# A per-layer gate projected from the residual before its norm factor is known, with the factor multiplied in at the read-out

## The edit

The gate's projection reads `xT * g_ple` without the norm factor. DVE writes these products right behind the adds of the experts' sum, which go by banks (channels 0 to 511 for both tiles, then 512 to 1023) instead of by tiles. The two sums of squares run inside the first gate tile, behind its chunks 4 and 6. At the read-out DVE computes the reciprocal of the root and multiplies the projection in PSUM with it into `mT`; ACT applies the sigmoid there. The gate's `tile_norm` calls are gone.

```diff
@@ PE
             first_projection(range(6, DT))
-            plain_sums(PLE)
-            plain_sums(PLE + 1)
-            one_tile("ple0", hsrc, 0, 4, ready=h_ready, at=DT)
+            pe.wait_ge(x_ready, 6)
+            one_tile("ple0", hsrc, 0, 4, ready=h_ready, at=DT,
+                     between=[(4, lambda: plain_sums(PLE)), (6, lambda: plain_sums(PLE + 1))])
+            pe.wait_ge(S["rt_tile"], PLE + 2)
@@ ACT
+            def first_squares(tt):
+                for b in range(2):
+                    act.wait_ge(x_ready, 4 + 2 * b + tt + 1)
+                    act.activation(of_tile(mT, b, tt), of_tile(xT, b, tt), ACT.Square).then_inc(S["sq_tile"], 1)
+
...
             def tile_gates(tt):
-                if tt:
-                    used_through(act, "ple0", 8)
-                else:
-                    act.wait_ge(S["tile_done"], 1)
                 for b in range(2):
-                    act.activation(of_tile(mT, b, tt), ps[:, 4 + 2 * tt + b, :].rearrange("p (c t) -> p c t", c=4),
-                                   ACT.Sigmoid).then_inc(S["gate_ready"], 1)
+                    act.wait_ge(S["gate_in"], 2 * tt + b + 1)
+                    act.activation(of_tile(mT, b, tt), of_tile(mT, b, tt), ACT.Sigmoid).then_inc(S["gate_ready"], 1)
 
             act.activation(rt[:, 15:16], eps[:, 0:1], ACT.Sqrt)
-            tile_squares(mT, 0, 4)
-            tile_squares(mT, 1, 4)
+            first_squares(0)
+            first_squares(1)
             tile_root(PLE)
             tile_root(PLE + 1)
@@ DVE
-            for tt in range(TT):
-                for b in range(2):
+            def gained_x(cs, tt):
+                for c in cs:
+                    here = slice(tt * P, (tt + 1) * P)
+                    dve.tensor_scalar(tile(hT, c)[:, here], tile(xT, c)[:, here], col("g_ple", c), None, ALU.mult)\
+                        .then_inc(h_ready, 1)
+
+            for b in range(2):
+                for tt in range(TT):
                     dve.tensor_tensor(of_tile(xT, b, tt), wide_tile(G_OUT, b, tt), of_tile(xT, b, tt), ALU.add)\
                         .then_inc(x_ready, 1)
+                dve.wait_ge(x_ready, 4 + 2 * b + 1)
+                gained_x(range(4 * b, 4 * b + 4), 0)
+            dve.wait_ge(x_ready, 8)
+            gained_x(range(DT), 1)
...
             def gated_embed(tt):
+                dve.wait_ge(S["rt_tile"], PLE + tt + 1)
+                at = slice(T + tt * P, T + (tt + 1) * P)
+                link(dve.reciprocal(rs[:, at], rs[:, tt * P:(tt + 1) * P]))
+                if tt:
+                    used_through(dve, "ple0", 8)
+                else:
+                    dve.wait_ge(S["tile_done"], 1)
+                for b in range(2):
+                    dve.tensor_tensor(of_tile(mT, b, tt), ps[:, 4 + 2 * tt + b, :].rearrange("p (c t) -> p c t", c=4),
+                                      rs[:, at].unsqueeze(1).broadcast_to((P, 4, P)), ALU.mult).then_inc(S["gate_in"], 1)
                 for b in range(2):
                     dve.wait_ge(S["gate_ready"], 2 * tt + b + 1)
                     m = of_tile(mT, b, tt)
                     link(dve.tensor_tensor(m, wide_tile(0, b, tt), m, ALU.mult))
                     dve.tensor_tensor(of_tile(xT, b, tt), m, of_tile(xT, b, tt), ALU.add).then_inc(x_ready, 1)
-
-            for tt in range(TT):
-                tile_norm(PLE + tt, lambda c: col("g_ple", c))
```

More of the change, by code:

```diff
@@ L249, in program @@
             "ytok_ready taken gu_copied_act gu_copied_dve turned gates_ready gates_turned gates_copied mixed "
-            "gate_ready conv_ready yg_ready lam_in lam_exp ri_ready lru_exp lru_e lru_sqrt gated_ready "
+            "gate_in gate_ready conv_ready yg_ready lam_in lam_exp ri_ready lru_exp lru_e lru_sqrt gated_ready "
             "pq_ready scores_kept tok_ready idx_ready cv_ready cv_exp dots_ready gelu_ready coef_ready "
```

## The program it belongs to

```python
def rmsnorm(x, g):
    y = x * lax.rsqrt(jnp.mean(x * x, axis=-1, keepdims=True) + NORM_EPS)
    return y * g

# first block, DEPTH = 1, x: (1, 256, 1024)
x = x + moe(rmsnorm(x, g_ffn[i]), ...)                       # 32 experts, top 4
gate = jax.nn.sigmoid(jnp.einsum('bsd,de->bse', rmsnorm(x, g_ple[i]), w_ple_gate[i]))
x = x + jnp.einsum('bsp,pd->bsd', p[i], w_ple_proj[i]) * gate
return rmsnorm(x, g_final)
# second block
hn = rms_norm(h, norm_mix[0])
h = h + rglru_block(hn, ...)     # a_w_in, conv, gates, softplus(-lambda), scan, a_w_out
```

## Where the time went without the edit

| | |
|---|---|
| time, median of 3 runs | 2740.02 us (2736.17 to 2744.99) |
| the profiled execution | 2737.11 us, span 2735.0 us |
| busy, share of the span | PE 92%, DVE 50%, ACT 23%, POOL 18% |
| stage of the experts | to about 1083 us |
| gate tiles, input projections of the recurrence | about 1087 to 1188 us |
| stage with row gathers from DRAM | from about 1227 us |

### Its profile

How to read it: one execution, slowest core, us unless ns; L and a number is a source line. 1 busy time by engine, 2 the same in 40 slices (tenths; PEclk the granted TensorE clock), 3 DMA queues, 4 the chain that set the end, 5 groups by cost and what they waited for, 6 DMA issues and landing times.

```text
span 2735.0 us, 30447 instructions
## 1 busy us (share of the span) xinstructions
PE 2507.5 (92%) x10712; PEld 1286.7 (47%) x10712; DVE 1371.6 (50%) x3805; ACT 626.5 (23%) x1464; POOL 494.9 (18%) x534
## 2 busy tenths in 40 slices
PE   9899999999999999998987789989899899788786
PEld 6744444444444444995643334436344446333332
DVE  2412222222212212757667776775675775678753
ACT  0300110001100101232222242332332432332212
POOL 1000000000000000003333332332332332334340
PEclk9989999999999999998999999999999999999999
DMA  7679999999999997449999999999999999999994
GB/s 250 261 318 409 429 428 428 429 429 429 427 429 429 429 428 306 170 170 404 421 420 421 421 419 378 419 420 418 419 418 417 408 388 417 407 393 421 421 422 203
DMA packets 135687, 1058.04 MB, mean 387 GB/s; under 512 B 15744, under 2 KB 16168, under 8 KB 45472
## 3 DMA queue, kind: packets, MB, share of 16 engines
q0 software_dynamic: 75104, 540.07, 48.1%
q1 hardware_dynamic: 60480, 516.70, 45.7%
HBM read 1055.64 MB, written 2.63 MB: 387 GB/s over the span
## 4 chain that ended last, share of the span: by engine, by line
PE 54%; DMA 27%; DVE 14%; ACT 3%; issue 2%; SPq 0%; DVEq 0%; POOL 0%; POOLq 0%
PE ps L745 16%; DMA big<-in_uv,small 15%; PE ps L1215 14%; DMA big<-in_w_gate_up 11%; DVE big L2140 5%; PE ps L735 4%; PE ps L899 4%; PE ps L1168 2%; PE ps L1012 2%; PE ps L1028 1%; PE ps L781 1%; PE ps L595 1%; PE ps L667 1%; ACT small L1639 1%; PE ps L763 1%
## 5 line engine op out<-in xcount | busy, mean ns | idle before, releaser
L1215 PE MATMUL ps<-big,small 128*128 128x512 f32 x2048 | 979.5, 626 | 180.5 <-ACT small L1639 180.1
L2306 POOL DMA_INDIRECT big<-in_uv,small x512 | 484.4, 946 | 2147.3 <-DVE small L2120 1178.3
L1215 PEld LDWEIGHTS ps<-big,small 128*128 128x128 f32 x2048 | 393.3, 199 | 704.5 <-issue 435.0
L2140 DVE SCALAR_TENSOR_TENSOR big<-big,ps 128x1024 f32<-128x1024 f32 x512 | 612.3, 1217 | 219.0 <-DMA big<-in_uv,small 218.8
L745 PE MATMUL ps<-big 128*64 128x512 f32 x3072 | 701.2, 600 | 10.7 <-DMA big<-in_w_gate_up 7.0
L745 PEld LDWEIGHTS ps<-big 128*64 128x64 f32 x3072 | 205.5, 137 | 396.3 <-issue 357.6
L1639 ACT ACTIVATE small<-con,small 128x128 f32<-128x128 f32 x512 | 177.6, 394 | 319.7 <-DVE small L2169 267.2
L1878 DVE COPY big<-ps 128x512 f32<-128x512 f32 x32 | 22.1, 691 | 417.3 <-PE ps L745 417.3
L1864 DVE TENSOR_TENSOR big<-ps,big 128x256 f32<-128x256 f32 x64 | 27.2, 425 | 283.5 <-PE ps L763 283.5
L1634 ACT ACTIVATE small<-small 128x2 f32<-128x2 f32 x224 | 45.7, 204 | 485.0 <-DVE big L2140 484.5
L899 PEld LDWEIGHTS ps<-hT,ring 128*128 128x128 f32 x1152 | 134.4, 194 | 15.0 <-issue 10.8
(11 more groups left out here) (331 smaller groups left out, 1989.5 us busy)
## 6 DMA issues: line engine op xcount, KB each, us to landing
big<-in_w_gate_up SPq DMA_DIRECT2D x128, 2048.0 KB, 20.9
big<-in_w_down SPq DMA_DIRECT2D x64, 2048.0 KB, 22.4
ring<-in_peer_w_q SPq DMA_DIRECT2D x48, 512.0 KB
ring<-in_w_kv SPq DMA_DIRECT2D x22, 512.0 KB
ring<-in_w_in SPq DMA_DIRECT2D x16, 512.0 KB
ring<-in_a_w_in SPq DMA_DIRECT2D x16, 512.0 KB
big<-in_uv,small POOLq DMA_INDIRECT x512
ring<-in_ple_w_gate SPq DMA_DIRECT2D x16, 512.0 KB
```

The source lines that it names most:

```text
L1215: last = pe.matmul(ps[:, out_bank(f) + z, :], diagonal(k), rows(k)[:, D + z * BANK:D + (z + 1) * BANK], start=(k % PHASE == 0), stop=((k + ...
L2140: ins = dve.scalar_tensor_tensor(r, r, 1.0, tok, op0=ALU.mult, op1=ALU.mult, accum_out=dots[:, k % PICKS:k % PICKS + 1])
L2306: pool.indirect_dma_start(out=rows(k), out_offset=None, in_=io[f"uv{n // UNITS}"], in_offset=bass.IndirectOffsetOnAxis(ap=rows_at[:, at:at ...
```

## Forecast, written ahead of the run

TensorE was taken to bound the kernel where the change acts. A new wait of 3.7 us less 0.1 us saved gave 3.6 us, 0.13%, slower: 2743.6 us, range 2738 to 2750 us.

## Timing with the edit

New time over old: 1.0023, so close to no change.

| | before | after |
|---|---|---|
| median of 20 runs | 2739.9 us (2731.93 to 2747.82) | 2744.83 us (2738.7 to 2757.02) |
| ratio, 95% interval | | 1.0023 [1.0014, 1.0032] |
| span of the profiled execution | 2735.0 us | 2740.2 us |

The change is a small loss, inside the band of 0.3% and clear of zero: 0.23% of 2739.9 is 6.3 us (3.8 to 8.8).

What follows compares the result with a forecast made beforehand.

Steps and rivals of the forecast that it cites:

- the band of 0.3%: Whole program: the predicted change is too little to leave 0.3%; 83% within, 4% faster, 13% slower.
- the mechanism: First gate tile: later second sum delays root, Exp, softplus polynomial and read-out, so TensorE waits about 3.7 us.
- Starting the gate early saves nothing: Gate projection on TensorE: the same sums, 3.73 us, now run inside it; saved under 0.1 us.
- The size of the wait: TensorE after half of tile 1: ready at 1112.5, squares complete at about 1116.2, so it waits about 3.7 us.
- The wait is not given back: Behind tile 1: TensorE is busy 53.00 of 53.00 us, so later stages start that much later.
- The clock: Matmuls behind the wait: lower granted clock, with gathers falling less well, gives about 2750 us; 13% for slower outside 0.3%.

## Afterwards

### Why the prediction was right, and where it was short

The forecast was 2743.6 us, 3.6 us or 0.13% above the kernel before; measured were 2744.83 us and a ratio of 1.0023 [1.0014, 1.0032]. The direction, the band of 0.3% and the mechanism held.

**The main cause** of the loss is a new wait on TensorE, 3.74 us in one profile of the changed kernel and 3.75 in another, ahead of the weighted sums of the first tile's squares, and the lower clock behind it. The sums of squares that the norm needs now end late in the first gate tile; ScalarE, in program order, takes their roots before the Exp that the softplus polynomial needs; the polynomial, 4.9 us on VectorE, then stands ahead of the read-out. Two different edits that let the polynomial run early, each with the rest of the change in place, took the wait away and the loss with it: with the Exp issued ahead of the roots the ratio to the kernel before was 1.0005 [0.9994, 1.0015], with the sums put back ahead of the tile 1.0001 [0.9992, 1.0010]; the changed kernel itself, run beside them, had 1.0026 [1.0012, 1.0039]. The kernel before with only its polynomial started late, and nothing of the change, also lost: 1.0022 [1.0012, 1.0033], with a wait of 2.36 us. The intervals are too wide to tell its loss from that of the change.

**Starting the gate early saves nothing: right.** The forecast gave under 0.1 us, because TensorE was busy with the sums of squares until 0.05 us before the gate could start. In the second profile of the changed kernel, whose start ran at full clock, the stretch from the last mix to the weighted sums, less the wait, was 29.6 us against 29.5 before; without the gap ahead of the last projection matmuls, which was 0.2 us longer, it was 27.0 against 27.1. These are single profiles, and the ends of matmuls are modelled, so a tenth or two are not resolved. The sums of squares cost TensorE 3.6 to 3.7 us wherever they stood. Dropping the norm factor from TensorE's input hid a latency that was already hidden.

**The size of the wait: right.** The forecast of 3.7 us was built from durations of the kernel before: second sum over at 1103.5, polynomial from 1105.5, squares complete at 1116.2, TensorE there at 1112.5. In the profile after they were at 1102.6, 1104.5, 1115.1 and 1111.5. That profile's experts' stage ended 2.8 us earlier; counted from its end, all four are 1.7 to 1.9 us later than forecast, by the longer gap and lower clock at the start. A delay that all four share leaves the wait as it is.

**The wait is not given back: right.** TensorE was busy for 53.00 of 53.00 us in the stretch behind it, and from the weighted sums to the first product with gathered rows the three profiles with the wait took 137.3 to 138.2 us and the three without 135.5 to 135.8, so nothing was recovered there. For the rest of the program only the timed runs speak: with the polynomial started late in the kernel before, a wait of 2.36 us, they were 3.3 to 9.0 us longer.

**The clock: the term that was left out.** The forecast named a lower granted clock only as the way to end outside the band and put nothing for it in the sum. Behind the weighted sums' place it came in all three profiles with the wait, and in none of the three without: the weighted sums took 3.50, 3.75 and 3.52 us where they had taken 1.95, and the tail, from there to the first row product, grew by 1.5, 2.4 and 1.6 us. Wait and clock together are 5.3 us in one profile of the changed kernel and 6.2 in the other, taken at the first row product; the timed difference is 6.3 (3.8 to 8.8). The forecast's 3.6 us lies just below that interval. That is the step that was mis-sized: 3.6 us should have been 5.3 or a little more.

**What stays open.** TensorE stands idle between the experts' last mix and the last matmuls of the embedding's projection, and no engine is named as what it waits for. This gap was 2.42 to 4.33 us over six profiles of the two kernels and their variants. Both edits of the changed kernel that removed the wait had the long one, and a lower clock behind it: 3.9 us more than the profile of the kernel before, and 2.0 to 2.4 us more than the other two profiles with a low clock at the start. Whether these kernels have it in every execution was not tried, so it is not known what they would take without it. The traces hold a hint: instructions are loaded by a DMA queue of their own, in packets of 16 KB, and the last packet under way there landed 0.8 to 1.2 us into the gap in the four profiles with a gap of 2.42 to 2.79 us, but 2.0 and 2.6 us into it, beside another such packet, in the two with 4.3; TensorE went on 1.6 to 1.7 us behind that landing in five of the six and 2.4 in the sixth. So loading of instructions may set the gap; no run tests it.

### What to carry to other kernels

Before moving a reduction later to start a matmul earlier, look at what the matmul engine does in the time to be saved: if it is busy with that very reduction, nothing is there to win. Then follow every instruction that stands behind the reduction in its consumers' program order, including unrelated side work with a table load, for the move pushes it all into a part of the schedule that may have no slack. And when a wait of a few microseconds lands on a TensorE that is otherwise busy throughout, price it with the matmuls behind it at half clock, here another 1.5 to 2.8 us.

### What the runs showed of the hardware

How long TensorE was idle did not by itself say whether the clock would fall. L878 are the last 8 records of the embedding's projection, L922 the 16 records of the weighted sums. Idle times of 2.42 and 2.62 us were followed by full speed (L878 at 1.97 us both times); 2.36, 2.74 and 2.79 us were followed by a lower clock (3.52 us at L922 instead of 1.95; 3.43 and 2.47 us at L878), as were all of 3.74 us and more. Later in the program, ahead of one short matmul of two records (L914, the sums of a later norm), the same idle time had both outcomes: behind 3.50 us the granted clock was 0.50 in the profile of the kernel before, behind 3.49 us it was 1.00 in that with the Exp ahead of the roots. The loss differed for equal idle times: behind 3.74 and 3.75 us, in the two profiles of the changed kernel, it was 1.5 and 2.8 us, read at the matmuls right behind. Behind the gap of 4.33 us, in the changed kernel with the Exp issued ahead of the roots, the granted clock was 0.50, the lower of the two levels, for all of the 3.54 us of the matmuls behind it:

```profile
1080.47:1084.80 4.33, 0.01 (x1) 0.04 (x1) 4.07 (x13) 2.00 (x4) 0.00 (x0) 0.84 0.05 8
1084.80:1088.34 3.54, 3.54 (x8) 2.82 (x9) 3.47 (x20) 1.58 (x2) 0.00 (x0) 0.50 0.16 30
```

These are windows of that kernel: from and to, length, busy us of PE, PEld, DVE, ACT and POOL with counts, granted clock, DMA share, GB/s. ScalarE's table load, by contrast, was free where the engine had time: with the Exp ahead of the roots one load of 1.28 us more than in the changed kernel ran ahead of the root's wait for the sums, and no engine waited for it.
